# Attention and retention layer: gated rows and cached keys transposed by DMAs instead of TensorE

## What was changed

Gated rows go to row buffers (`rows_a`, three of them, and `rows_b`, two), and SyncE issues one transposing DMA from SBUF to SBUF for each attention unit, for the sample rows and for each retention block. Each cached group has two such DMAs, issued four step groups ahead. TensorE's `oa`, `rb` and `ct` go, and their evictions. The gain `gsub` is multiplied into the weights of branch A on VectorE, once for each half. These weights (and branch B's) now lie in the place of `Wq`, are loaded after the cached units' end, and the output weights move up by one place. The retention's keys (`rt`) stay on TensorE. In the plan the transposes are no fill work any more.

```diff
+TURN_DMA_US = 1.5
+TURN_LANDS_US = 2.5
-    Woa = [Wv[:, 0:4, :], Wrz[:, 0:4, :]]
+    Woa = [Wq[:, 0:4, :], Wrz[:, 0:4, :]]
+    rows_a = [ar.take(384) for _ in range(3)]
+    rows_b = [ar.take(512) for _ in range(2)]
 # plan, middle
-            for u2, j2 in groups[k + 2] if k + 2 < len(groups) else ():
+            for u2, j2 in groups[k + 4] if k + 4 < len(groups) else ():
                 if u2[0] == "s" and u2[1] < 8 and j2 == 0:
-                    for i in range(2):
-                        put(("ct", u2[1], i))
+                    step("turn_keys", u2[1])
 # TensorE: these three (and their evictions) go
-        def ct(g, i, bk):
-        def rb(b, n, bk):
-        def oa(b, n, bk):
 # TensorE, gate
+                if i == 0:
+                    need("gsub_w", fb // 4)
 # VectorE
         def gated_b(b):
+            if b >= 3:
+                e.wait_ge(*at("obT", b - 2))
         def gated_a(u):
             e.wait_ge(*at("ors", u))
+            if u in rows_before:
+                e.wait_ge(*at("oaT", rows_before[u]))
+        def norm_gain(i):
+            e.wait_ge(*at("w", "oab", 0, i))
+            e.tensor_scalar(out=Woa[i], in0=Woa[i], scalar1=gsub, scalar2=None, op0=ALU.mult
+                            ).then_inc(up("gsub_w", "gsub_w", i), 1)
+        def gate_in(fb, t, half):
+            if (fb, t) == gate_order[0]:
+                norm_gain(0)
         def gate(fb, t, half):
+            if state["gate"] == 5:
+                norm_gain(1)
 # GpSimd
         def values(step, pt, last):
             if last and u[0] == "s" and u[1] < 7:
-                e.wait_ge(*at("ct", u[1], 1))
+                for i in range(2):
+                    e.wait_ge(*at("kcT", u[1], i))
                 e.wait_ge(*at("pv_mm", u, j))
                 load_cache(u[1] + 1)
 # SyncE
+        def turn_keys(g):
+            e.wait_ge(*at("kc", g))
+            for i in range(2):
+                if g:
+                    e.wait_ge(*at("s_mm", ("s", g - 1), 2 * i + 1))
+                e.dma_start_transpose(out=kcT[i].rearrange("p b h k -> p (b h) k"),
+                                      in_=kc[:, 2 * i:2 * i + 2, :].rearrange("p b c -> p (b c)")
+                                      ).then_inc(up("kcT%d" % i, "kcT", g, i, by=16), 16)
+        def gated_a(u):
+            e.wait_ge(*at("gated_a", u))
+            if u == "sf":
+                e.dma_start_transpose(out=oaT[:, :, 0:NS], in_=gate_s[0][0:NS, :]).then_inc(...)
+                return
+            e.dma_start_transpose(out=oaT[:, u[2], c0:c0 + 128 * n].rearrange("p (m t) -> p m t", m=n),
+                                  in_=rows_a[rows_slot[u]][:, 0:128 * n]).then_inc(...)
+        def gated_b(b):
+            e.wait_ge(*at("gated_b", b))
+            e.dma_start_transpose(out=obT[:, :, c0:c0 + nt], in_=rows_b[b % 2] if b else gate_s[1][0:NS, :]).then_inc(...)
```

More of the change, by code:

```diff
@@ L143 @@
 LATER_US = 1.0
-FLOAT_US = 2.0
+TURN_DMA_US = 1.5
+TURN_LANDS_US = 2.5
 class Plan:
@@ L152, in __init__ @@
         self.nbank = {"p": 0, "f": 0, "c": 0}
-        self.postponed = []
-        self.behind_gate = []
     def add(self, *step):
@@ L265, in estimate @@
             return self.estimate_attention(kind, *args)
+        if kind == "turn_keys":
+            on("sp", 2 * TURN_DMA_US)
+            return
         if kind in ("squares", "sf"):
@@ L279, in estimate @@
         b, bk = args[0], args[-1]
-        wide = args[1] if kind in ("oa", "rb") else 1
-        product = on("pe", self.PE_US.get(kind, 0.38) * self.part((kind, *args)) * wide, *self.inputs((kind, *args[:-1])), at("bank", bk))
+        product = on("pe", self.PE_US.get(kind, 0.38) * self.part((kind, *args)), *self.inputs((kind, *args[:-1])), at("bank", bk))
         act = self.ACT_US.get(kind)
         if act:
-            product = on("act", act + 0.37 * (wide - 1), product)
+            product = on("act", act, product)
         if kind in ("za", "rz"):
@@ L287, in estimate @@
         elif kind in self.DVE_US:
-            product = on("dve", self.DVE_US[kind] + 0.27 * (wide - 1), product)
+            product = on("dve", self.DVE_US[kind], product)
         made["bank", bk] = product
@@ L294, in estimate @@
             made["root_b", b] = on("pool", ROOT_US, on("dve", 1.0, product))
-    PE_US = {"za": 1.9, "rk": 1.9, "rv": 1.9, "rz": 1.9, "rq": 0.95, "ro": 0.75, "ct": 0.6}
-    ACT_US = {"za": 0.6, "rz": 0.6, "rv": 0.6, "rq": 0.4, "ro": 0.8, "oa": 0.68}
-    DVE_US = {"rk": 0.7, "rt": 0.42, "rs": 0.7, "ru": 0.9, "rb": 0.42, "ct": 0.69}
+    PE_US = {"za": 1.9, "rk": 1.9, "rv": 1.9, "rz": 1.9, "rq": 0.95, "ro": 0.75}
+    ACT_US = {"za": 0.6, "rz": 0.6, "rv": 0.6, "rq": 0.4, "ro": 0.8}
+    DVE_US = {"rk": 0.7, "rt": 0.42, "rs": 0.7, "ru": 0.9}
     @staticmethod
@@ L307, in inputs @@
         keys = {"rt": [("rk", b)], "rs": [("rt", b), ("rq", (b + 1) // 2, 3)], "ru": [("rv", b), ("rk", b)],
-                "ro": [("rs", b), ("state", b)], "rb": [("gated_b", b + f[-1] - 1)],
-                "oa": [("gated_a", "sf" if b == 0 else ("p", (b + 1) // 3, 3))]}
+                "ro": [("rs", b), ("state", b)]}
         return [self.made.get(key, 0.0) for key in keys.get(kind, [])]
@@ L364, in middle @@
         whole_fill = sum(cost(f) for f in base) + 17 * self.PE_US["za"]
-        self.clock = {"pe": 0.0, "act": 0.0, "dve": 0.0, "pool": 0.0}
+        self.clock = {"pe": 0.0, "act": 0.0, "dve": 0.0, "pool": 0.0, "sp": 0.0}
         self.made = {}
@@ L368, in middle @@
         filled = stepped = 0.0
-        heads_left = {t: 4 for t in range(len(TILES))}
         def step(*s):
@@ L389, in put @@
                 self.add("load_gates0")
-            if f[0] not in ("oa", "rb", "ct"):
-                filled += cost(f)
+            filled += cost(f)
         def emit(item):
@@ L400, in emit @@
             elif kind == "gated_b":
[L401 to L404, removed]
-            else:
[L406 to L409, removed]
+                self.on("sp", TURN_DMA_US, self.made["gated_b", u])
+            else:
+                self.on("sp", TURN_DMA_US, self.made["gated_a", u])
         def ready(item):
@@ L433, in wait @@
             bk = 6 + self.nbank["f"] % 2
-            late = FLOAT_US if f[0] in ("oa", "rb") else 0.0
-            return max([self.made.get(("bank", bk), 0.0)] + [x + late for x in self.inputs(f)]) - self.clock["pe"]
+            return max([self.made.get(("bank", bk), 0.0)] + self.inputs(f)) - self.clock["pe"]
         def put_next(limit):
@@ L508, in middle @@
         first_gates = [(self.gate_order()[i], i) for i in range(2)]
-        first_of_b = OUT_TILES[self.PASSES[0][0][0]][0]
         while base or floats or later or gates:
[L511 to L514, removed]
             if not put_next(0.1):
@@ L523, in middle @@
                     else:
-                        self.behind_gate, floats = floats, []
+                        put(floats.pop(0))
                 elif not put_next(3.0):
@@ L555, in output @@
             for _ in range(8 * len(tiles)):
[L556 to L559, removed]
                 self.add("gate", *order[n], n % 2)
-                if n == 0:
-                    for f in self.behind_gate:
-                        self.add(*f, self.bank("f"))
                 n += 1
@@ L671, in _write_program @@
     Wgate = [Wz, Wrq, Wrk, Wrv]
-    Woa = [Wv[:, 0:4, :], Wrz[:, 0:4, :]]
-    Wob = [Wv[:, 4:8, :], Wrz[:, 4:8, :]]
-    Wout = [WA[:, i * 4096:(i + 1) * 4096].rearrange("p (k n) -> p k n", k=8) for i in range(2)]
+    Woa = [Wq[:, 0:4, :], Wrz[:, 0:4, :]]
+    Wob = [Wq[:, 4:8, :], Wrz[:, 4:8, :]]
+    Wout = [WA[:, (i + 1) * 4096:(i + 2) * 4096].rearrange("p (k n) -> p k n", k=8) for i in range(2)]
     kT = KVQ[:, 0:8192].rearrange("p (h t) -> p h t", h=4)
@@ L732, in _write_program @@
     vb = ar.take(512)
+    last_oc = ar.take(128, F32)
+    ar = Area(WA[:, 8192:12288])
+    rows_a = [ar.take(384) for _ in range(3)]
+    rows_b = [ar.take(512) for _ in range(2)]
     ptile = [ar2.take(768) for _ in range(3)]
@@ L740, in _write_program @@
     Rb = [ar2.take(512) for _ in range(2)]
-    oc = [ar2.take(384, F32), ar.take(128, F32)]
+    oc = [ar2.take(384, F32), last_oc]
     och = [oc[0][:, 0:128], oc[0][:, 128:256], oc[0][:, 256:384], oc[1]]
@@ L767, in unit_keys, with turned_rows @@
         return max(0, j - first) * 128, len(TILES[u[1]]) * 128
[L769 to L775, removed]
+    def turned_rows(b):
+        return [("oaT", "sf")] if b == 0 else [("oaT", ("p", (b + 1) // 3, h)) for h in range(4)]
     scores_in = [one[0] for s in steps if s[0] == "scores" for one in s[1:]]
@@ L1034, in ro @@
             ins.then_inc(up("fill_mm", "ro_mm", b), 1)
[L1036 to L1043, removed]
-        def rb(b, n, bk):
-            take(bk, "obT", b)
-            need("gated_b", b + n - 1)
-            out_tr(bk, b, n, obT, gate_s[1]).then_inc(up("fill_mm", "rb_mm", b), 1)
-        def oa(b, n, bk):
-            take(bk, "oaT", b)
```

(66 more changed lines are left out.)

## What the kernel has to compute

```python
qa, ka, va, za, qb, kb, vb, zb, ga, gb = jnp.split(rmsnorm(x, norm_g) @ w_in, points, axis=-1)
qa, ka = rmsnorm(qa, qn_g), rmsnorm(ka, kn_g)          # 4 heads, two halves of 64
oa = diff_attention(qa, concat(cached k, ka), concat(cached v, va))   # 128-d values
ob, state = retention(qb, kb * 128 ** -0.5, vb, state)                # 4 heads of 128
oa = rmsnorm(oa, subln_g) * (1.0 - lam_init) * silu(za)
ob = rmsnorm(ob) * silu(zb)
m = sigmoid(ga + b_gate[0]) * (oa @ w_oa) + sigmoid(gb + b_gate[1]) * (ob @ w_ob)
y = x + m @ w_out
```

## Baseline

| | before |
|---|---|
| time, median (lowest to highest) of 3 runs | 735.13 us (733.84 to 736.94) |
| span of the profiled execution, slowest core | 728.7 us |
| span of the 8 cores | 726.2 to 728.7 us |
| TensorE busy | 679.3 us (93%) |
| VectorE, ScalarE, GpSimd busy | 351.6, 375.7, 221.8 us (48%, 52%, 30%) |
| granted TensorE clock of the core | 0.995 |
| chain that ended last | PE 79%, ACT 6%, DVE 6%, issue 5%, DMA 2%, POOL 1% |
| 200 to 400 us: TensorE, ScalarE, VectorE busy, DMA share | 187.3, 139.2, 108.5 us, 0.27 |
| start of the first and of the last of 128 key transposes (L956) | 158.0 and 370.9 us |
| 475 to 520 us: the same as from 200 to 400 us | 41.3, 19.5, 20.5 us, 0.76 |

### One profiled run, no edit

The page is one execution under the profiler, slowest core; times in us unless marked ns, Lnnn a source line. Parts: engine busy times, 40 slices in busy tenths (PEclk is TensorE's granted clock), DMA queues, the critical chain, the costliest instruction groups (busy, mean ns, idle before and its releaser), DMA issues.

```text
span 728.7 us, 16904 instructions; the slowest of 8 cores (726.2 to 728.7 us)
## 1 busy us (share of the span) xinstructions
PE 679.3 (93%) x5370; PEld 387.3 (53%) x5370; DVE 351.6 (48%) x978; ACT 375.7 (52%) x732; POOL 221.8 (30%) x585
## 2 busy tenths in 40 slices
PE   3989999899999998999999899999999999999997
PEld 1344555356565655656565565654444545666643
DVE  2585777334646364555745665563232224222243
ACT  3375765577667677666767776662422201333300
POOL 2064444604243241232412333254222201222210
PEclk9999999999999999999999999999999999999999
DMA  8946996695040440404130300039900069600033
GB/s 171 179 129 186 249 247 145 128 166 63 3 59 3 59 54 7 60 2 59 21 40 1 67 2 3 1 49 163 203 6 1 0 189 275 187 1 1 1 115 131
DMA packets 40776, 62.48 MB, mean 86 GB/s; under 512 B 19121, under 2 KB 21297, under 8 KB 39922
## 3 DMA queue, kind: packets, MB, share of 16 engines
q0 software_dynamic: 23136, 25.33, 24.8%
q1 hardware_dynamic: 17554, 36.08, 15.4%
HBM read 68.77 MB, written 17.83 MB: 119 GB/s over the span
## 4 chain that ended last, share of the span: by engine, by line
PE 79%; ACT 6%; DVE 6%; issue 5%; DMA 2%; POOL 1%; DVEq 0%; ACTq 0%; POOLq 0%
PE psall L800 14%; PE psall L828 12%; PE psall L1094 8%; PE psall L1062 8%; PE psall L1068 8%; PE psall L1083 8%; PE psall L931 7%; PE psall L891 5%; PE psall L970 3%; ACT TMP L1194 2%; DMA WB<-w_in 2%; PE psall L873 1%; PE psall L817 1%; ACT TMP L1214 1%; PE psall L956 1%
## 5 line engine op out<-in xcount | busy, mean ns | idle before, releaser
L1194 ACT ACTIVATE TMP<-psall,consts 128x768 bf16<-128x768 f32 (+2 forms) x204 | 160.0, 829 | 34.5 <-PE psall L873 19.1
L1586 DVE SCALAR_TENSOR_TENSOR TMP<-TMP,psall 128x512 f32<-128x512 f32 (+2 forms) x80 | 47.4, 595 | 114.5 <-PE psall L1083 55.8
L828 PE MATMUL psall<-WA,XNT 128*128 128x512 bf16 (+1 forms) x408 | 97.3, 393 | 3.8 <-DVE XNT L1329 3.7
L800 PE MATMUL psall<-WB,XNT 128*128 128x512 bf16 (+1 forms) x408 | 96.4, 379 | 4.0 <-DVE TMP L1426 1.6
L1792 POOL TENSOR_TENSOR KVQ<-TMP 128x512 bf16<-128x512 f32 (+2 forms) x40 | 43.1, 1078 | 148.1 <-DVE TMP L1586 148.1
L931 PE MATMUL psall<-KVQ,TMP 128*128 128x129 bf16 x1088 | 85.5, 222 | 2.9 <-DVE TMP L1535 1.6
L1263 ACT ACTIVATE TMP<-psall,consts 128x512 f32<-128x512 f32 (+2 forms) x40 | 24.5, 613 | 106.0 <-PE psall L1062 75.2
L931 PEld LDWEIGHTS psall<-KVQ,TMP 128*128 128x128 bf16 x1088 | 66.1, 98 | 23.6 <-issue 19.0
L828 PEld LDWEIGHTS psall<-WA,XNT 128*128 128x128 bf16 (+1 forms) x408 | 39.8, 101 | 50.9 <-issue 11.2
L891 PE MATMUL psall<-KVQ 64*128 64x384 bf16 (+2 forms) x408 | 54.0, 312 | 8.1 <-ACT TMP L1194 5.7
L800 PEld LDWEIGHTS psall<-WB,XNT 128*128 128x128 bf16 (+1 forms) x408 | 37.7, 98 | 42.3 <-issue 5.9
(11 more groups left out here) (167 smaller groups left out, 1094.3 us busy)
## 6 DMA issues: line engine op xcount, KB each, us to landing
OAB<-x_p SPq DMA_DIRECT2D x15, 512.0 KB, 8.1
y_p<-KVQ SPq DMA_DIRECT2D x24, 256.0 KB, 2.7
KVQ<-x_p SPq DMA_DIRECT2D x9, 512.0 KB, 6.6
k_p<-TMP SPq DMA_DIRECT2D x16, 256.0 KB, 3.0
v_p<-TMP SPq DMA_DIRECT2D x16, 256.0 KB, 4.6
WB<-w_in POOLq DMA_DIRECT2D x16, 256.0 KB, 7.3
WA<-ck POOLq DMA_DIRECT2D x8, 512.0 KB, 7.1
WA<-cv POOLq DMA_DIRECT2D x8, 512.0 KB, 10.0
```

The lines of the kernel that those rows point to most:

```text
L800: ins = e.matmul(banks[bk][0:nt, :], lhsT=XNT[:, kc_, c0:c0 + nt], rhs=Wt[:, kc_, :], start=(kc_ == 0), stop=(kc_ == 7))
L828: ins = e.matmul(banks[bk][0:nt, :], lhsT=XNT[:, c, c0:c0 + nt], rhs=Wt[:, c, :], start=(c == 0), stop=(c == 7))
L1194: ins = e.activation(out=p[:, 0:768].rearrange("p (c n) -> p c n", c=2)[:, :, c0:nq], in_=two[:, :, c0:nq], func=AF.Exp, bias=btab[:, col: ...
L1586: e.scalar_tensor_tensor(out=u[i][:, 0:n], in0=th[i][:, 0:n], scalar=1.0, in1=banks[4 * half + 2 + m][:, 0:n], op0=ALU.add, op1=ALU.mult). ...
```

## Timing with the edit

The kernel now needs 1.7% more time.

| | before | after |
|---|---|---|
| time, median of 4 runs each | 736.04 us (733.84 to 738.79) | 746.67 us (745.06 to 751.65) |
| ratio after to before, 95% interval | | 1.0168 (1.0133 to 1.0202) |
| profiled execution: its time; span of the slowest core; spans of all | not recorded; 728.7; 726.2 to 728.7 us | 747.17; 745.6; 735.0 to 745.6 us |
| TensorE busy | 679.3 us (93%) | 670.4 us (90%) |
| VectorE, ScalarE, GpSimd busy | 351.6, 375.7, 221.8 us | 338.2, 367.3, 221.5 us |

The kernel became slower by 1.7%. This ratio is taken over fast runs alone (in a second, slower state the cores of a die show a lower granted clock and a longer span) and so is not the quotient of the medians. Where the time went shows in a table by stage.

What follows compares the result with a forecast made beforehand. TensorE was taken to bound the middle stage: 14.8 us for 264 transposes plus 1 us for eviction waits, 16 us at most, less 4 us of costs, gave 12 us and 723 us, range 715 to 739 us.

Steps and rivals of the forecast that it cites:

- TensorE bounds the middle: Middle stage: its chain of waits is mostly TensorE matmuls; removing 264 transposes at 0.056 us each gains about 14.8 us.
- TensorE's wait for the exponentials of the attention units: Fill work thins out, so some exponentials will be waited for; part of the 4 us put against the gain.
- 57 transposing DMAs: DMAs replacing evictions: landings of 3 to 5 us should be hidden, keys being asked for four step groups ahead.
- At the turn the last rows land some 2 us later than an eviction: Turn into the merge: this landing is not hidden, some 2 us, part of the 4 us put against the gain.
- The multiplication by the gain: Output weights times the gain, on VectorE ahead of the gates: not hidden, 1 to 2 us of the 4 us.
- Its way to end slower: Cached groups: transposing DMAs landing at 10 us or more stall eight groups 3 us each, 744 us; slower 0.21.

## Review

### Why the prediction was wrong

The prediction was 723 us, 12 us faster; measured were 746.67 us, 1.7% slower.

**The main cause of the measured outcome: the last gated rows wait for DMA engines that are filled by weight loads.** At the turn into the merge, where the first gates are multiplied and then the gated rows meet their output weights, TensorE waited 1.7 us for an eviction before the change; after it, 15.2 to 19.6 us, core by core, for a transposing DMA. From the first gate matmul to the first merge matmul it took 24.2 us instead of 9.4. With the weight loads issued behind the rows instead of ahead of them this fell to 6.9 us, and the kernel took 729.85 us, 0.5% below before. With the store of the final state moved behind the rows and the weight loads left in place it stayed at 23.7 us. While both were on their way, one small packet of SyncE's queue passed for each packet of weights (426 for 424 in 16 us on one core), and a weight packet took some twenty times as long. In the profiled execution the turn lost 14.8 us and the middle gave 5.6; a start of the middle that was 3.1 us later stays open.

Step by step:

- *TensorE bounds the middle, and each transpose is worth 0.056 us of its order, 14.8 us for 264.* The rows bore it out: with the gated rows alone on DMAs the middle became 8.6 us shorter, where 104 transposes stood for 5.8 us. The other 2.8 us are not traced to one cause; TensorE's wait for the exponentials of the attention units, which the prediction expected to grow, fell to 1.7 us on every core, from between 5.6 and 5.9 us. With both parts it became only 5.6 us shorter, where 232 transposes of the middle stood for 13.0 us.
- *57 transposing DMAs, whose landings of 3 to 5 us are hidden in the middle.* There are 58. Nearly: medians were 2.5 us for rows and 4.0 us for keys. The keys cost time all the same. With the keys alone on DMAs the middle grew by 4.4 us: the first group came 1.5 to 3.5 us late, TensorE's wait to start a cached unit's values grew from 2.5 to 5.7 us, and behind such pauses the granted clock fell. With the whole change the first of these is small (up to 1.2 us on any core), the second is 5.7 to 5.9 us, and the clock falls three times in the middle of core 6, where it fell once before. With the rows alone the second is 2.4 us, and behind the first 10 us of the middle the clock falls once on one core and on no other. The windows of core 6 after the change, at the first two falls:

```profile
195.00:200.00 5.00, 2.67 (x29) 2.28 (x30) 3.09 (x13) 3.05 (x11) 0.87 (x5) 0.68 0.02 5
...
350.00:355.00 5.00, 3.21 (x40) 2.41 (x37) 4.09 (x13) 2.46 (x4) 3.21 (x9) 0.88 0.13 28
355.00:360.00 5.00, 5.00 (x35) 2.59 (x32) 2.76 (x6) 2.42 (x3) 0.84 (x2) 0.78 0.89 112
```

  So the wait for a cached unit's values is long in both kernels with the keys on DMAs (5.7 to 5.9 us) and short in both with the keys on TensorE (2.4 and 2.5 us). That the key transposes had been work that TensorE could do in these pauses is argued from this and not tried by itself.
- *At the turn the last rows land some 2 us later than an eviction.* This is the step that failed: the turn grew by 14.8 us. The step took the landing time of a transfer in an empty stretch (2.5 us for a copy within SBUF) for one in a stretch where the engines are full. The DMA issues of before had a nearer row (tiles, queue, count, KB, us to landing):

```profile
r_s<-r SPq DMA_DIRECT2D x1, 256.0 KB, 7.0
r_p<-r SPq DMA_DIRECT2D x1, 256.0 KB, 25.7
```

  SyncE's store `r_p<-r`, issued at that very turn, landed in 25.7 us, while the store `r_s<-r` of the same size, at another time, took 7.0 us. The table of before had a DMA share of 0.76 from 475 to 520 us, too. Nobody waited for a DMA there before, so the full engines cost nothing; the change made the critical path pass through them.
- *The multiplication by the gain costs 1 to 2 us.* With the weight loads issued behind the rows it takes 0.74 us on VectorE for each half, and no wait for it shows.
- *Its way to end slower* came near in size by luck: it gave 744 us, by a stall of 3 us at each of eight key groups. What came was one stall, of rows and not of keys, at the turn.

The change carried a gain that the turn hid. With the rows alone on DMAs and three of the four megabytes of weights issued behind them, the kernel took 719.98 us, 1.6% below before.

### What to carry to other kernels

Before work moves from a compute engine to DMAs, read the DMA share of the very stretch in which its result is waited for, and take the landing time from a transfer of that stretch, not from the median of a group: here the same transposes took 2.5 us in the middle and 20 us beside 4 MB of weights. A load that is not needed at once can be issued behind the small urgent transfer instead of ahead of it; keep ahead only what is needed first: with no load ahead the gates waited 3.7 to 6.4 us for their weights, with one ahead not at all. Small work on a bounding engine can be worth less than its busy time if it fills pauses: here 128 key transposes of 7.2 us gave nothing.

### What the runs showed of the hardware that was not expected

A transposing DMA can hold the engine that issues it: SyncE needed 9.13 us to issue 96 KB of rows (three blocks of 128 x 128 in bf16) at the turn into the merge, and 1.17 us with the loads out of the way, so the DMAs behind it in SyncE's order started late as well. Full DMA engines alone did not do it: 7 us earlier, with the weight loads already running, one took 1.27 us. The slow one was issued while that one and the store were still undone. With the store moved behind, the next transposing DMA took 1.34 us on core 7, with one earlier DMA undone, and the one after it 8.36 us, with two. The count is not the whole of it: at the turn after the change the last of the three took 1.43 us behind four undone ones, as the weights ran out. The change adds 35,136 packets for 8.5 MB (52,690 against 17,554 on SyncE's queue, 44.60 against 36.08 MB), about 242 bytes each.

After a pause of TensorE the lower clock outlasted the pause: with the keys alone on DMAs, five microseconds of full work ran at 0.50 of the clock behind a wait of 3.3 us. At the turn after the change the first eight merge matmuls took 3.30 us on one core (core 3, granted clock 0.57 in that stretch) in the chain of waits, against 1.89 us before.
